# Norm between layers: affine step moved to ScalarE, weight split reordered behind the last residual

### What does this kernel compute?

```python
def _rmsnorm(x, g):
    xf = x.astype(jnp.float32)
    y = xf * lax.rsqrt(jnp.mean(xf * xf, axis=-1, keepdims=True) + EPS)
    return (y * g.astype(jnp.float32)).astype(x.dtype)

def _modulate(x, g, mod, j):
    return _rmsnorm(x, g) * (1 + mod[:, 3 * j + 1, None]) + mod[:, 3 * j, None]

def _ffn_half(h, mod, j, g, w1, w3, w2):
    u = _modulate(h, g, mod, j)
    return h + 0.5 * mod[:, 3 * j + 2, None] * ((jax.nn.silu(u @ w1) * (u @ w3)) @ w2)
```

### What was edited?

In `norm` VectorE no longer applies the gain: it multiplies `h` by the reciprocal root only, in one instruction over all tokens instead of one for each half. ScalarE applies gain and shift in place in `nut`, one instruction for each half, and then copies the result over all tokens into `uh`; the copy of a tile is issued behind the affine step of the tile after it, except for the first tile. VectorE's low part becomes one subtraction of `uh` from `nut`. The load of the Ln and Exp table goes from ahead of tile 6 of `last_residual` to the head of `norm_rstd`. In VectorE's `last_residual` the split of a panel comes right behind the residual of the same tile instead of behind that of the next tile, and for the last tile behind `norm_var`.

```diff
--- before.py
+++ after.py
@@ -533,8 +533,7 @@
 
             def norm_rstd(n):
                 c0 = norm_conds(n)
-                if n == 0:
-                    log_exp()
+                log_exp()
                 act.wait_ge(var_ready, n + 1)
                 rsqrt(nrs[:, c0:T], nvar[:, c0:T], rstd_ready)
 
@@ -543,11 +542,24 @@
                 sh = modc(l, 3 * j)
                 act.wait_ge(norm_gain, n + 1)
 
-                for t in range(KT):
+                def affine(t):
                     act.wait_ge(ut_ready, 8 * n + t + 1)
                     for k, a, b in conds(c0):
-                        last = act.activation(uh[:, t, a:b], nut[:, t % 4, a:b], ACT.Identity, bias=mod[:, sh + t, k:k + 1])
-                    last.then_inc(uh_ready, 1)
+                        last = act.activation(nut[:, t % 4, a:b], nut[:, t % 4, a:b], ACT.Identity,
+                                              scale=normA[:, t, k:k + 1], bias=mod[:, sh + t, k:k + 1])
+                    last.then_inc(aff_ready, 1)
+
+                def high(t):
+                    act.wait_ge(aff_ready, 8 * n + t + 1)
+                    act.activation(uh[:, t, c0:T], nut[:, t % 4, c0:T], ACT.Copy).then_inc(uh_ready, 1)
+
+                affine(0)
+                high(0)
+                for t in range(1, KT):
+                    affine(t)
+                    if t > 1:
+                        high(t - 1)
+                high(KT - 1)
 
             def first_norm():
 
@@ -568,8 +580,6 @@
                 for i in range(2):
                     for j in range(4):
                         t = 4 * i + j
-                        if t == KT - 2:
-                            log_exp()
                         if j % 2:
                             have(act, pair_done[j // 2], G0 + i + 1)
                         else:
@@ -1122,15 +1132,11 @@
                     g = g.rearrange("p (a b) -> p a b", b=1).broadcast_to([128, KT, 2])
                     stt(out=normA[:, :, :], in0=mod[:, sc:sc + 8, :], scalar=1.0, in1=g, op0=ALU.add,
                         op1=ALU.mult).then_inc(norm_gain, 1)
-                    dve.wait_ge(norm_gain, n + 1)
                 dve.wait_ge(rstd_ready, n + 1)
 
                 def low(t):
                     dve.wait_ge(uh_ready, 8 * n + t + 1)
-                    for k, a, b in conds(c0):
-                        last = stt(out=ul[:, t, a:b], in0=nut[:, t % 4, a:b], scalar=mod[:, modc(l, 3 * j) + t, k:k + 1],
-                                   in1=uh[:, t, a:b].bitcast(f32), op0=ALU.add, op1=ALU.subtract)
-                    last.then_inc(u_ready, 1)
+                    dve.tensor_tensor(ul[:, t, c0:T], nut[:, t % 4, c0:T], uh[:, t, c0:T].bitcast(f32), ALU.subtract).then_inc(u_ready, 1)
 
                 for t in range(KT):
                     if j is None:
@@ -1139,10 +1145,7 @@
                             op0=ALU.mult, op1=ALU.mult).then_inc(out_ready, 1)
                         continue
                     wait(dve, u_ready, 8 * n + t - 3)
-                    for k, a, b in conds(c0):
-                        last = stt(out=nut[:, t % 4, a:b], in0=h[:, t, a:b], scalar=normA[:, t, k:k + 1], in1=nrs[:, a:b],
-                                   op0=ALU.mult, op1=ALU.mult)
-                    last.then_inc(ut_ready, 1)
+                    dve.tensor_tensor(nut[:, t % 4, c0:T], h[:, t, c0:T], nrs[:, c0:T], ALU.mult).then_inc(ut_ready, 1)
                     if t == 1:
                         low(0)
                     elif t > 2:
@@ -1196,11 +1199,9 @@
                             last = stt(out=h[:, t, a:b], in0=bank[j][:, a:b], scalar=hgate[:, t, k:k + 1],
                                        in1=h[:, t, a:b], op0=ALU.mult, op1=ALU.add)
                         last.then_inc(pair_done[j // 2] if j % 2 else res_ready, 1)
-                        if t:
-                            split(B0 + (t - 1) // 4 + 1, (t - 1) % 4)
-                        if t == KT - 1:
+                        if (i, j) == (1, 3):
                             norm_var(n)
-                            split(B0 + 2, 3)
+                        split(B0 + i + 1, j)
 
             def residual(B, G, t0, c0, q=None):
```

### Where does the old version spend its time?

How to read it: one execution, slowest core, us unless ns; L and a number is a source line. 1 busy time by engine, 2 the same in 40 slices (tenths; PEclk the granted TensorE clock), 3 DMA queues, 4 the chain that set the end, 5 groups by cost and what they waited for, 6 DMA issues and landing times.

```text
span 3191.3 us, 49644 instructions
## 1 busy us (share of the span) xinstructions
PE 3079.9 (97%) x17614; PEld 2606.0 (82%) x17614; DVE 2048.4 (64%) x3836; ACT 1375.4 (43%) x2132; POOL 135.8 (4%) x120
## 2 busy tenths in 40 slices
PE   7999989999999999999999999999999999999998
PEld 5888868888887678877888878887888888699898
DVE  4776767777744744435665765756787775766555
ACT  4222355565544642224222332224565555654544
POOL 0000100101000000001000100001000000000000
PEclk9999999999999999999999999999999999999999
DMA  7554411111122023232543534543111113145454
GB/s 268 186 182 160 170 60 47 46 53 46 54 86 80 27 80 99 92 99 92 180 159 136 182 131 139 190 145 112 60 59 53 53 60 130 62 141 177 157 180 150
DMA packets 101840, 365.57 MB, mean 115 GB/s; under 512 B 11216, under 2 KB 12880, under 8 KB 101584
## 3 DMA queue, kind: packets, MB, share of 16 engines
q1 hardware_dynamic: 98384, 353.02, 32.7%
q10 hardware_dynamic: 3328, 10.81, 1.0%
HBM read 362.67 MB, written 1.11 MB: 114 GB/s over the span
## 4 chain that ended last, share of the span: by engine, by line
PE 89%; DVE 6%; ACT 3%; issue 2%; DMA 1%; DVEq 0%; SPq 0%; ACTq 0%
PE bank L1787 72%; PE bank L2016 3%; PE bank L2014 2%; PE bank L2068 1%; DVE wlo L1075 1%; PE bank L2076 1%; PE bank L2247 1%; PE bank L2222 1%; PE bank L2086 1%; PE bank L2088 1%; ACT gc_row L931 1%; ACT scr L959 1%; PE bank L2058 1%; PE bank L2040 1%; PE bank L2233 1%
## 5 line engine op out<-in xcount | busy, mean ns | idle before, releaser
L1787 PE MATMUL bank<-uh,whi 128*128 128x512 f32 (+1 forms) x3008 | 1110.7, 369 | 36.2 <-DVE ul L1131 24.0
L1787 PE MATMUL bank<-ul,whi 128*128 128x512 f32 (+1 forms) x3008 | 1083.3, 360 | 0.0
L1787 PE MATMUL bank<-uh,wlo 128*128 128x512 f32 (+1 forms) x3008 | 1081.5, 360 | 0.5 <-DVE scr L1492 0.3
L498 ACT ACTIVATE whi<-raw 128x1024 fp32r<-128x1024 f32 x520 | 548.6, 1057 | 1076.2 <-PE bank L1787 1075.0
L1075 DVE TENSOR_TENSOR wlo<-raw,whi 128x1024 fp32r<-128x1024 f32 x520 | 635.5, 1222 | 421.6 <-ACT whi L498 413.8
L1787 PEld LDWEIGHTS bank<-uh,whi 128*128 128x128 f32 x3008 | 575.4, 191 | 137.0 <-issue 61.4
L1787 PEld LDWEIGHTS bank<-uh,wlo 128*128 128x128 f32 x3008 | 574.0, 191 | 84.6 <-issue 6.2
L1787 PEld LDWEIGHTS bank<-ul,whi 128*128 128x128 f32 x3008 | 575.7, 191 | 74.2 <-issue 6.3
L1787 PE MATMUL bank<-bh,whi 128*128 128x512 f32 (+1 forms) x1088 | 387.7, 356 | 6.4 <-DVE wlo L1075 5.6
L1787 PE MATMUL bank<-bl,whi 128*128 128x512 f32 (+1 forms) x1088 | 385.5, 354 | 0.0
L1787 PE MATMUL bank<-bh,wlo 128*128 128x512 f32 (+1 forms) x1088 | 385.5, 354 | 0.0
(11 more groups left out here) (268 smaller groups left out, 3159.2 us busy)
## 6 DMA issues: line engine op xcount, KB each, us to landing
raw<-stream SPq DMA_DIRECT2D x524, 512.0 KB, 3.4
ada_raw<-stream SPq DMA_DIRECT2D x131, 512.0 KB, 4.3
gc_row<-gc_rows ACTq DMA_DIRECT2D x16, 512.0 KB, 3.8
h<-h_in SPq DMA_DIRECT2D x1, 2048.0 KB, 10.6
m<-stream SPq DMA_DIRECT2D x4, 512.0 KB, 12.5
cst<-consts SPq DMA_DIRECT2D x1, 1104.0 KB, 12.7
scr<-stream SPq DMA_DIRECT2D x2, 512.0 KB, 16.5
lmat<-cond ACTq DMA_DIRECT2D x2, 512.0 KB, 4.2
```

What stands on the lines that cost most here:

```text
L498: act.activation(whi[:, j, :], raw[:, j, :], ACT.Copy).then_inc(hi_ready, 1)
L1787: last = mm(bank[j if to is None else to][:, c0:T], w(t, a), x[:, t, c0:T], start=n == 0, stop=n == 3 * kts - 1)
```

### What were the times without the change?

| | before |
|---|---|
| time, median of 3 runs (lowest to highest) | 3193.23 us (3193.04 to 3193.56) |
| profiled execution: time; span | 3193.23 us; 3191.3 us |
| granted TensorE clock, mean over the span | 0.988 |
| busy TensorE; VectorE; ScalarE | 97%; 64%; 43% |
| chain that ended last: TensorE; VectorE; ScalarE; DMA | 89%; 6%; 3%; 1% |
| TensorE waiting for `ul` of `norm` (line 1131) | 24.0 us in 6 waits, the longest 5.1 us |

### What did the forecast say?

TensorE was the limit, so later restarts at norms reach the end whole: three norms at 1.3 us, first output projection 0.5, second 2.1, last norm 1.2, about 7.5 us slower. Forecast 3200.5 us, range 3196.3 to 3203.5.

### What happened to the run time?

Slower: a run takes 0.57% more time than it did.

| | before | after |
|---|---|---|
| time, median of 6 runs (lowest to highest) | 3193.39 us (3191.78 to 3194.71) | 3211.85 us (3210.41 to 3213.51) |
| span of the profiled execution | 3191.3 us | 3209.2 us |
| mean granted TensorE clock | 0.988 | 0.986 |

The ratio is 1.0057 with a 95% interval of 1.0045 to 1.007: slower by 18.5 us. The direction is the one forecast, the size more than twice the 7.5 us of the forecast.

What follows compares the result with a forecast made beforehand.

Steps and rivals of the forecast that it cites:

- The slip of the last residual behind a full down projection: VectorE's split waits for ScalarE's square and copy: 3.65 us per tile instead of about 2, last residual about 0.9 us later.
- The second output projection (256 tokens): A tile comes each 2.88 us but takes some 3.05: slip of about 1.2 us, 2.1 us in the sum.
- The last down projection: With a tile each 2.16 us, the fourth tile's split comes about 1.2 us late for TensorE.
- The table load: Load of 1.283 us stands behind the last copy, so Ln starts +0.3 us later, about +0.7 in the 256-token norm.
- The first tile's path: Scale, two affine halves (0.92 us), copy and difference take 2.9 us instead of 2.7: +0.2 us.
- VectorE's cheaper later tiles gain nothing: No gain from them, since TensorE, at the 0.50 clock after its gap, doesn't wait for those tiles.
- The strongest way to the other side: Wait for ScalarE absorbed, no residual slips, only 0.5 us at each of five norms: 3195.7 us; chance of same 0.35.

### Why the direction was right and the size wrong

The main cause of the 18.5 us is the new place of VectorE's weight split, right behind the residual of the same tile. Put alone into the kernel before, it cost 13.0 us (3206.58 against 3193.59 us); with it alone put back, the changed kernel cost 6.5 us instead of 18.5. The prediction named this mechanism and two others (a later table load, a longer path of the first tile), and forecast 7.5 us; its terms as printed add up to 7.7, and to 8.0 if the 0.9, 0.3 and 0.2 us that it gives for a norm behind a full down projection are taken as 1.4 and not 1.3. Point by point, where n = 1, 3 and 4 are the norms behind a full down projection, n = 2 and 5 those behind an output projection, and a gap is TensorE's time from the last matmul ahead of a norm to the first behind it:

- **The slip of the last residual behind a full down projection: mechanism right, size wrong; this is the step that failed.** The forecast was steps of 3.65 us (residual, wait for ScalarE's square and copy, split) and a slip of 0.9 us at three norms. Measured were one step of 3.67 us and six of 3.90, and a last residual 2.46 us behind the last panel instead of 0.04: a slip of 2.42 us. The step was priced with 1.17 us for the split, near the 1.21 that it takes where it runs alone, and with nothing for GpSimd. In its new place the split starts some 0.9 us behind GpSimd's add of the square, while that add still runs, and takes 1.47 us. With the new place alone and the add cut to 16 columns the split took 1.22 us, a step 3.66, the last residual came 0.99 us behind the panel, close to the forecast, and the kernel took 3200.88 us instead of 3206.58. The Trainium skill (SBUF — State Buffer, section "SBUF: two separate sides") says that a VectorE operation with two SBUF inputs and a GpSimd operation that reads SBUF contend for a shared port pair, and that whichever starts first has it for the whole instruction. The traces agree as to the order: the split first, the add takes 1.54 us instead of 1.29; the add first, the split takes 1.47 instead of 1.22. The runs show that the add lengthens the split, not that a port is the reason.

- **The second output projection (256 tokens): right.** Forecast a slip of 1.2 us and 2.1 us in all; measured 1.3 and, for the gap at n = 5, 2.41.

- **The last down projection: the size about right, the wait in the main another.** Forecast a stall of 1.2 us, because a split comes too late for TensorE. Measured 1.06 us in two waits, 0.82 for the residual that frees the bank and only 0.24 for the split, and another 0.4 us between the last panel and the end. TensorE's two waits after the change:

```profile
3194.49 0.39 PE L1788 MATMUL bank<-bh,whi 128*128 128x256 f32 x1 [0.82 <-DVE h L1199]
3197.15 0.39 PE L1788 MATMUL bank<-bh,whi 128*128 128x256 f32 x1 [0.24 <-DVE wlo L1085]
```

- **The table load: right where nothing hides it.** Forecast 0.3 us at each wide norm, as the load of 1.283 us ends behind the variance; Ln came 1.04 us behind the variance's start instead of 0.73. At the 256-token norm it was 1.46 instead of 0.45, of which about 0.8 us reach the restart of TensorE (0.76 with the load alone moved; forecast 0.7). Moving the load alone cost 3.2 us, with an interval that just includes no change.

- **The first tile's path: too low by half.** Forecast +0.2 us, measured +0.41. The pair of affine halves was put at 0.92 us, near the 0.91 that a pair of the old activations takes, which had only a bias per partition (495 ns each, overlapping); with scale and bias per partition one takes 586 ns and the pair 1.09 us. The two lines, before and after (ns min, median, max):

```profile
L549 ACT ACTIVATE uh<-m,mod x72: 491/495/512, 405.8 to 2992.6; 128x256 fp32r<-128x256 f32 x72
```

```profile
L548 ACT ACTIVATE m<-m,mod,normA x72: 583/586/602, 409.5 to 3008.9; 128x256 f32<-128x256 f32 x72
```

  The Trainium skill (ScalarE: Activation LUTs, section "What ACT_TABLE_LOAD costs") gives about 93 ns for each such per-partition operand; the trace agrees, with 91 ns.

- **That VectorE's cheaper later tiles gain nothing: borne out as a net result.** The new division of the norm alone made the kernel slower, by 4.7 us, and the gap at each 512-token norm longer by 0.4 us.

- **The clock after a longer gap: not in the sum.** In the profiled execution, TensorE had waited 1.40 us for the last square at n = 3 and ran the second sum at a granted clock of 0.50, the 1.2 GHz level; at n = 1, behind a wait of 1.41 us, the clock was 1.00. The rows after the change, TensorE's sums at n = 1 and n = 3:

```profile
405.16 1.13 PE L1831 MATMUL bank<-scr,cst 128*128 128x512 f32 x2 [1.41 <-ACT scr L532]
...
1843.06 2.08 PE L1831 MATMUL bank<-scr,cst 128*128 128x512 f32 x2 [1.40 <-ACT scr L532]
```

  That put the variance 0.95 us later at this norm. The table load then hid under it (Ln 0.72 us behind the variance's start instead of 1.04), so that the gap was 0.62 us longer than at n = 1 and n = 4. Why the clock fell at n = 3 alone is not shown; with the split's place alone moved, the gap at n = 3 was 10.27 us against 10.25 at n = 1. The stretch at the low clock after the restart had no common trend: the stage behind n = 1 took 1.0 us less than before, the one behind n = 3 1.0 us more.

- **What stays open.** Of the 11.0 us between forecast and measurement, 4.6 are the slip at three norms (2.42 us instead of 0.9), some 2.4 the other terms above, and about 4 are not explained by them. In the two profiled executions the gaps explain 13.2 of 17.9 us, the last down projection with the tail 1.5; 3.3 us lie elsewhere. Of every kernel run, also with the table load alone moved, 2.4 us or more of the added span lie outside the gaps. Two stretches have a part of this in every kernel. Up to the last panel ahead of n = 1 the others were 0.3 to 1.3 us later than the kernel before (1.2 with the whole change), and 0.5 us even with the norm's division alone, which changes nothing ahead of that panel; so part of such a difference comes without a cause in the change. And from the restart behind n = 4 to the last panel ahead of n = 5, where layer 1's heads open, the others took 1.4 to 2.7 us more (1.7 with the whole change): TensorE waits there once for 4.0 us in the profile before and for 4.4 to 6.1 in the others, behind a vector that comes back from HBM. Its load took 4.2 us to land in the profile before and 4.0 to 4.9 in the others, 4.0 with the whole change, so the landing alone does not account for the wait. Whether the changes cause this or one profile of each kernel shows only chance was not tried.

The strongest way to the other side, that the wait for ScalarE is absorbed and no residual slips, did not occur: the last residual slipped at four of the five norms, n = 1, 3, 4 and 5.

### What carries over to other kernels?

Before work is moved closer behind its producer, add up the whole loop that it closes (here residual, square, copy, split) and compare it with the pace of the engine it serves: 3.67 us against a panel each 4.08 looks safe, but after two panels that come together, and with each step stretched to 3.90, the last one was 2.46 us late, with nothing behind it to absorb that. Price an operation by rows from the place where it will run, with what runs beside it there, and an activation by rows with the same operands. One place in the order can be worth more than the instructions saved: VectorE's busy time fell from 2048.4 to 2044.2 us while the kernel grew by 18.5.

### What did the runs show of the hardware?

A subtraction of 1024 columns on VectorE that starts while GpSimd's add of 512 columns has 0.38 us left is longer by 0.25 us (1.47 against 1.22). An add that starts while the subtraction has 0.39 us left is longer by the same (1.54 against 1.29), and one that starts with 0.65 us left by 0.52 (1.81). In all three the later one grew by 0.13 to 0.14 us less than the time that the earlier one still ran, and the one that started first was not held up. Activations with scale and bias per partition took 586 ns for 256 columns, against 495 ns with a bias alone.
